# Reordering the ends of an attention and three weight splits in a three-layer fp32 kernel

## What was changed

Nothing is computed that was not computed before, and no product is left out. (1) The transposes of panel 3 move from behind the values panel to between its two halves on PE; on DVE the drains of these transposes move to between the second and the third product of the modulation weights. (2) PE no longer waits for all banks before the attention, but at steps 0, 2 and 4 for all but two, all but one, and all. (3) GpSimd waits for the transposes of panels 0 to 2 (12 of `xp_full`) before it loads the bias. (4) The first six of the eight groups of the output projection's first tile are issued within the attention's last six steps. (5) At g = 5 of both feed-forward heads ACT's split stands behind the relu, ahead of `high_half(4)`, instead of ahead of the stage at g = 6. (6) At the key compression DVE's split stands ahead of the blocks instead of behind them.

```diff
-A_WALK = [("p", 0), ("p", 1), ("x", 0), ("p", 2), ("x", 1), ("p", 3), ("x", 2), ("v", 0), ("x", 3)]
+A_WALK = [("p", 0), ("p", 1), ("x", 0), ("p", 2), ("x", 1), ("p", 3), ("x", 2), ("v", 0)]
+A_BANKS = {0: 2, 2: 1, 4: 0}
+A_OUT = 6
...
-            gp.wait_ge(sem("acc_free"), 4 + 4 * len(A_WALK))
+            gp.wait_ge(sem("xp_full"), 12)
...
-                    b = banks[m] if banks else bank()
-                    for k in range(nk):
+                    b = banks[m] if banks else begun if begun is not None and m == 0 else bank()
+                    for k in range(A_OUT if begun is not None and m == 0 else 0, nk):
...
+                    if between and half == 0:
+                        between()
...
+                        if s in A_BANKS:
+                            pe.wait_ge(sem("acc_free"), c("bank", -A_BANKS[s]))
...
+                elif kind == "v":
+                    panel_natural(lambda: turn_x(3))
...
-            pe.wait_ge(sem("acc_free"), c("bank"))
...
+            def first_out(k):
+
+                sl = c.base("slab") % 2
+                if k == 0:
+                    pe.wait_ge(sem("s_done"), NUA)
+                    wait(pe, "lo_done", c("slab", 1))
+                    out_bank.append(bank())
+                pe.wait_ge(sem("xo_lo"), k + 1)
+                three(out_bank[0][:], (w_hi[sl][:, 2 * k * P:(2 * k + 1) * P], w_lo[sl][:, 2 * k * P:(2 * k + 1) * P]),
+                      (h_hi[:, k, :], h_lo[:, k, :]), k == 0, False)
+
+            def beside_a(s):
+
+                side(SIDE_A, s, pair_a)
+                k = s - (NUA + 7 - A_OUT)
+                if k >= 0:
+                    first_out(k)
...
                             elif g == 6:
-                                split()
                                 s5_stage(1)
                             b = full(1 if g in (5, 7) else 0)
                             A(relu[:, g % 2, 0:HT], b[:, 0:HT], ACT.Relu).then_inc(sem("relu_done"), 1)
+                            if g == 5:
+                                split()
                             if g:
                                 high_half(g - 1, 1)
...
                 elif kind == "v":
-                    natural(lambda t, b: free(cp(a_v[:, t, p * 512:(p + 1) * 512], b[:])), 4)
+                    split()
+                    c.add("slab")
+                    ada(2, 0)
+                    c.add("bank", 4)
+                    turned_x(3)
+                    c.add("bank", -8)
+                    ada(2, 0)
+                    natural_end(lambda t, b: free(cp(a_v[:, t, p * 512:(p + 1) * 512], b[:])))
+                    c.add("bank", 4)
...
             V.engine_nop().then_inc(sem("gates_copied"), 1)
+            split()
             step(V.memset(bl[:], 0.0), V.memset(kblk[:], 0.0), V.memset(vblk[:], 0.0))
             blocks(0)
             split_blocks(0)
-            half(uT, 0)
+            half(uT, 0, begun=True)
```

More of the change, by code:

```diff
@@ L475, in three, with slab_t @@
                 return last
-            def slab_t(x, nk=KT, tiles=2, ready=None, first=True, final=True, after=None, banks=None, n=T):
+            def slab_t(x, nk=KT, tiles=2, ready=None, first=True, final=True, after=None, banks=None, n=T, begun=None):
                 s = c.base("slab") % 2
@@ L499, in _, with panel_natural @@
             H = tile_of(h_hi, h_lo)
-            def panel_natural():
+            def panel_natural(between=None):
                 bs = [bank() for _ in range(TT)]
@@ L571, in half_tiles, with tail @@
                     c.add("slab", 2)
-            def tail(x, ready=None):
+            def tail(x, ready=None, begun=None):
                 for s in range(2):
-                    slab_t(x, ready=ready if s == 0 else None)
+                    slab_t(x, ready=ready if s == 0 else None, begun=begun if s == 0 else None)
                 c.add("tails")
@@ L764, in _, with turn_x @@
             first_norm()
+            def turn_x(p):
+                pe.wait_ge(sem("qn_done"), TT * (p + 1))
+                for b in range(4):
+                    transposes([a_qn[:, p % 2, t, b * P:(b + 1) * P] for t in range(TT)], "xp_full")
             for kind, p in A_WALK:
@@ L767, in _ @@
                     first_panel()
-                elif kind != "x":
+                elif kind == "p":
                     panel_natural()
-                else:
-                    pe.wait_ge(sem("qn_done"), TT * (p + 1))
-                    for b in range(4):
-                        transposes([a_qn[:, p % 2, t, b * P:(b + 1) * P] for t in range(TT)], "xp_full")
-            pe.wait_ge(sem("acc_free"), c("bank"))
+                elif kind == "v":
+                    panel_natural(lambda: turn_x(3))
+                else:
+                    turn_x(p)
             def score_a(u):
@@ L790, in pair_a @@
                         (h_hi[:, k, t * P:(t + 1) * P], h_lo[:, k, t * P:(t + 1) * P]), True)
-            attention_a(score_a, value_a, lambda s: side(SIDE_A, s, pair_a))
-            tail(H, ready=("xo_lo", "xo"))
+            out_bank = []
+            def first_out(k):
[12 more added lines that the diff above has]
+                    first_out(k)
+            attention_a(score_a, value_a, beside_a)
+            tail(H, ready=("xo_lo", "xo"), begun=out_bank[0])
             ffn()
@@ L1940, in _, with turned_x @@
             ada_base[0] = c.base("ada")
+            def turned_x(p):
+                for i in range(4):
+                    dve.wait_ge(sem("xp_full"), 4 * p + i + 1)
+                    o = (a_qT if p < 2 else a_kT)[:, 4 * (p % 2) + i, :]
+                    free(ts_(o, ps_of(c)[:], aqk_g[:, p // 2:p // 2 + 1], HD ** -0.5 if p < 2 else 1.0, ALU.mult, ALU.mult))
+                    c.add("bank")
             for kind, p in A_WALK:
@@ L1951, in _ @@
                 elif kind == "v":
[L1952 to L1959 removed]
+                    split()
[6 more added lines that the diff above has]
+                    natural_end(lambda t, b: free(cp(a_v[:, t, p * 512:(p + 1) * 512], b[:])))
+                    c.add("bank", 4)
+                else:
+                    turned_x(p)
             ada_put()
@@ L2115, in _, with half @@
             free(V.engine_nop())
-            def half(tile, k, between=lambda: None):
-                split()
+            def half(tile, k, between=lambda: None, begun=False):
+                if not begun:
+                    split()
                 for m in range(2):
```

5 lines of the change are left out of this document (removed).

## The computation

```python
def chunked_relpos_attention(h, w_in, q_gain, k_gain, rel_bias, w_out):
    q, k, v = jnp.split(h @ w_in, 3, axis=-1)
    q = rms_norm(q.reshape(B, S, A_HEADS, A_HEAD_DIM), q_gain) * (A_HEAD_DIM ** -0.5)
    k = rms_norm(k.reshape(B, S, A_HEADS, A_HEAD_DIM), k_gain)
    ...
        s = jnp.einsum('bihd,bjhd->bhij', qc, kb).astype(jnp.float32) + bias
    ...
        p = jax.nn.softmax(s, axis=-1).astype(vb.dtype)
        return jnp.einsum('bhij,bjhd->bihd', p, vb)
    ...
    return o @ w_out

def squared_relu_mlp(h, w1, w2):
    return jnp.square(jax.nn.relu(h @ w1)) @ w2

def compress(kv_raw, pos, w1, w2):
    ...
    blocks = kv_raw[:, idx] + pos[None, None, :, None, :]
    ...
    return jax.nn.gelu(blocks @ w1) @ w2
```

## The kernel as it stood

| | us |
|---|---|
| time, median of 3 runs (lowest, highest) | 1819.48 (1816.9, 1821.91) |
| time of the profiled execution | 1814.58 |
| its span, first to last instruction | 1812.7 |
| PE busy | 1744.6 (96%) |
| DVE busy | 1175.0 (65%) |
| ACT busy | 665.9 (37%) |
| mean granted clock of TensorE | 0.994 |

### Its profile

How to read it: one execution, slowest core, us unless ns; L and a number is a source line. 1 busy time by engine, 2 the same in 40 slices (tenths; PEclk the granted TensorE clock), 3 DMA queues, 4 the chain that set the end, 5 groups by cost and what they waited for, 6 DMA issues and landing times.

```text
span 1812.7 us, 24294 instructions
## 1 busy us (share of the span) xinstructions
PE 1744.6 (96%) x9361; PEld 1439.4 (79%) x9361; DVE 1175.0 (65%) x2441; ACT 665.9 (37%) x1081; POOL 101.1 (6%) x194
## 2 busy tenths in 40 slices
PE   4998999999999999999999999999999999899999
PEld 3776769888888898888888888888888888666687
DVE  7777666876467655655454548874587478657564
ACT  4324673523232343233231325322323342366512
POOL 0001100001000100100000000010001100000000
PEclk9999999999999999999999999999999999989999
DMA  9354323436333534552323123445335422310351
GB/s 374 116 186 170 118 66 143 140 116 189 124 116 136 171 110 166 198 186 93 140 93 140 70 105 130 155 128 206 128 128 171 154 88 93 124 45 24 145 193 47
DMA packets 45471, 245.98 MB, mean 136 GB/s; under 512 B 6256, under 2 KB 6480, under 8 KB 27440
## 3 DMA queue, kind: packets, MB, share of 16 engines
q1 hardware_dynamic: 24848, 155.36, 23.9%
q0 software_dynamic: 20512, 89.11, 14.7%
HBM read 229.23 MB, written 15.22 MB: 135 GB/s over the span
## 4 chain that ended last, share of the span: by engine, by line
PE 78%; DVE 13%; ACT 4%; issue 2%; DMA 2%; SPq 0%; DVEq 0%; ACTq 0%
PE ps L474 68%; DVE w_lo L1485 3%; ACT w_hi L1058 1%; DMA ada_raw<-in_ada 1%; PE ps L810 1%; PE ps L943 1%; DVE ada_raw L1509 1%; DVE ada_first L1870 1%; PE ps L645 1%; DVE pre L1602 1%; PE ps L932 1%; PE ps L668 1%; PE ps L968 1%; PE ps L923 1%; PE ps L654 1%
## 5 line engine op out<-in xcount | busy, mean ns | idle before, releaser
L1485 DVE TENSOR_TENSOR w_lo<-w_raw,w_hi 128x2048 fp32r<-128x2048 f32 x136 | 311.6, 2291 | 140.7 <-ACT w_hi L1058 140.4
L1058 ACT ACTIVATE w_hi<-w_raw 128x2048 fp32r<-128x2048 f32 x136 | 260.1, 1913 | 352.3 <-PE ps L474 321.6
L474 PE MATMUL ps<-h_hi,w_hi 128*128 128x512 f32 (+1 forms) x1008 | 377.2, 374 | 8.4 <-DVE w_lo L1485 6.4
L474 PE MATMUL ps<-h_lo,w_hi 128*128 128x512 f32 (+1 forms) x1008 | 372.1, 369 | 0.0
L474 PE MATMUL ps<-h_hi,w_lo 128*128 128x512 f32 (+1 forms) x1008 | 371.9, 369 | 0.0
L474 PEld LDWEIGHTS ps<-h_hi,w_hi 128*128 128x128 f32 x1008 | 190.0, 189 | 43.1 <-DVE w_lo L1485 7.7
L474 PEld LDWEIGHTS ps<-h_hi,w_lo 128*128 128x128 f32 x1008 | 190.0, 188 | 32.0
L474 PEld LDWEIGHTS ps<-h_lo,w_hi 128*128 128x128 f32 x1008 | 190.1, 189 | 30.4
L474 PE MATMUL ps<-hid_hi,w_hi 128*128 128x512 f32 (+1 forms) x576 | 211.4, 367 | 0.0
L474 PE MATMUL ps<-hid_hi,w_lo 128*128 128x512 f32 (+1 forms) x576 | 210.6, 366 | 0.0
L474 PE MATMUL ps<-hid_lo,w_hi 128*128 128x512 f32 (+1 forms) x576 | 210.5, 366 | 0.0
(11 more groups left out here) (391 smaller groups left out, 2430.7 us busy)
## 6 DMA issues: line engine op xcount, KB each, us to landing
w_raw<-in_slabs SPq DMA_DIRECT2D x136, 1024.0 KB, 4.8
ada_raw<-in_ada POOLq DMA_DIRECT2D x104, 512.0 KB, 5.0
s_tables<-s_tab POOLq DMA_DIRECT2D x4, 2692.0 KB, 9.2
s_t<-s_tables POOLq DMA_DIRECT2D x4, 2692.0 KB, 9.9
ada_first<-in_ada SPq DMA_DIRECT2D x16, 512.0 KB, 15.1
a_bias<-in_a_bias POOLq DMA_DIRECT2D x16, 256.0 KB, 3.1
xT<-in_xT SPq DMA_DIRECT2D x4, 512.0 KB, 6.1
s_toeplitz<-KTp POOLq DMA_DIRECT2D x32, 64.0 KB, 3.3
```

The costliest lines, as they stand in the source:

```text
L474: last = mm(o, l, r, start=start and n == 0, stop=stop and n == 2)
L1058: A(w_hi[s][:], w_raw[:, s, :], ACT.Copy).then_inc(sem("hi_done"), 1)
L1485: tt(w_lo[s][:], w_raw[:, s, :], w_hi[s][:].bitcast(F32), ALU.subtract).then_inc(sem("lo_done"), 1)
```

## Forecast, written ahead of the run

TensorE, busy 1744.6 of 1812.7 us, was taken as the bound, leaving 68 us of standing to win from. Terms 4.9 + 1.9 + 2.1 + 1.0 = 9.9 off the median 1819.48 gave 1809.6 us, range 1804.5 to 1815.5.

## On the chip

The edit saved 0.68% of the run time.

| | before | after |
|---|---|---|
| median, us (lowest, highest), 5 runs each | 1819.48 (1814.78, 1822.29) | 1806.05 (1804.88, 1809.41) |
| profiled execution, us (its span) | 1814.58 (1812.7) | 1805.88 (1804.1) |
| mean granted clock of the profiled execution | 0.994 | 0.995 |

The ratio is 0.9932, with a 95% interval of 0.9921 to 0.9943: the change saves 13.4 us between the medians, but only 8.7 between the two profiled executions. The forecast was 9.9.

The account below looks back on a forecast made before the run.

Parts of the forecast that it names:

- all terms at their upper ends: Whole kernel: every term's gain at its upper bound, 12.3 us in all, giving 1807.2 us.
- Opening: Start of the attention: VectorE's second unit starts at 159.8 in place of 164.72, 4.9 us won; bounds 2.4 and 5.4.
- signs of being wrong: VectorE's weight-load wait behind 148.83 growing, a values' drain over 1.5 us after the panel's end, or time above 1815.5.
- Rival (a): Attention's opening: bias loads push the weight loads by 3.0 us, opening gives 2.4, in all 7.4, 1812.1 us; chance 0.14.
- End of the attention: Output projection: six groups moved ahead of the last value products win 1.9 us; bounds 0.6 and 3.3.
- Heads: Both feed-forward layers' heads: earlier ScalarE split shortens TensorE's pauses to 1.3 and 0.7, 2.1 us won; bounds 0 and 2.1.
- Nets: Compression nets: VectorE's earlier split wins 1.0 us despite a new 0.6 us wait; bounds -0.6 and 1.5.
- (b): Compression nets lose 0.6 us by the later blocks and win nothing back: 8.3 in all, 1811.2 us; chance 0.12.
- (c): Opening's gain is given back inside the attention, if something not started earlier sets the loop's pace: 5.0, 1814.5 us; chance 0.08.
- Rival (d): Slower: TensorE granted the lower clock after more pauses; 30 us more of it gives 1824.5 us; chance 0.03.

Follow-up runs that it names:

- x_slab: The kernel after the change, with the weight split of the attention's first step moved to step 10 on ScalarE and step 12 on VectorE; one execution, 1805.80 us.
- x_best: The kernel after, with later bias loads, the attention's first split at steps 10/12, five groups ahead (two, one, two), later VectorE head split, nets' fills before split; 1803.29 us.

## Afterwards

### Why the prediction was right, point by point

**Faster, by about that much.** The median of 1806.05 lies in the range, 3.6 us below the forecast of 1809.6. By place the sum was 9.2 for 9.9. That the median fell in the range was in part luck: the 13.4 us are more than the 12.3 that all terms at their upper ends give, and only the allowance for the scatter of the runs covered them.

**Opening, 4.9: 4.87.** The chain was the right one. The transposes' drains vanished in VectorE's wait, the bias was there in time, ScalarE's split ended at 157.68 and the second unit ran 28.0 us behind the panel instead of 33.3. That is 5.2 us for VectorE, of which TensorE got 4.87, so that the hit to a tenth is in part luck. Two details were off. I had the values' drains stay where they were; they came 0.8 us later behind late weight loads. And I named the split as what is late next; `x_slab` shows that TensorE's own 24 products are level with it, so that the term's upper end of 5.4 was all there was to have: even without the split it is 33.96 less 28.52, 5.4. Two of the signs of being wrong showed, weakly: VectorE's wait at the second weight load grew from 0.20 to 0.51, and the values' last drain ended 1.7 us behind the panel's last product (157.33 and 155.67), for 1.5 named.

**Rival (a)** was right in direction and wrong in size: weight loads land 0.45 us later on the mean, not 3.0, and the split hides nearly all of it. The Trainium skill, DMA: Bandwidth & Descriptors, section Queues, rings and completion order, says that on each DMA engine descriptors are consumed in ring order, and that a later one may still finish its write before an earlier one. The opening came out nearer to that rule than to the rival; the traces agree that tiles queued behind a load do not hold it up by the 3.0 us that one of them took, and show a delay of some tenths beside it, for which the section gives no size.

**End of the attention, 1.9: 1.3.** The mis-sized term. I priced a group at the 0.69 of an uninterrupted run and let a third of the delay fall into waits. A group that follows other work took 0.8 (259.62 to 260.43, behind the value products, is 0.81; the one behind it 0.69), and the last transposes came 2.05 us later against the opening's shift, not 1.4: none of the three groups' 2.07 fell into a wait. From there on TensorE has no wait at all, so no more waits were to be filled there. What was left is the dearer price of a group alone: the other grouping of `x_best` (two, one and two) won about 0.4 more.

**Heads, 2.1: 2.3.** VectorE's queue is what is late next, with pauses of 1.26 and 0.61 where 1.3 and 0.7 were named.

**Nets, 1.0: 0.8 against the trace of before**, with a new wait of 0.84 for 0.6. The loads were the reason, as argued; the trace of before happened to show the shortest wait for one, and against the mean of the four traces with the old order the gain is 1.6. Rivals (b) and (c) fell: the nets win, and from the first norm on the opening's gain is whole.

**From the sum to the median.** This is the step that failed: the forecast was 3.6 us too high, and the surplus over the places is 4.2 us (13.4 less 9.2). I took the sum off the median as if the 4.9 us between median and profiled run were the same in both kernels; after, they are 0.2. The traces account for some 2.2 us of that surplus: a longer wait for a load at the nets (0.8) and the lower clock behind the pauses of the opening and the first head (0.8 and 0.6). Where the rest comes from stays open. Rival (d) had the clock as a term of its own, which the sum left out, but with the wrong sign: I feared more stretches at the lower level, and the mean clock rose from 0.9909 to 0.9940.

### What to carry to other kernels

Where engines stand for two things in a row, an edit that removes one of them may show nothing in the time; look in the timeline for what it moved, and try both together before giving one up. Price a moved piece of work at what it costs between the work it lands in, and look which instruction another engine awaits before a long one is put ahead of it: one place later the same split paid. And when the profiled execution is the fastest of its kernel's runs, look for what the others have that it has not; here it was in part clock lost behind pauses and a longer wait for a load.

### What the runs showed of the hardware

A group of three products cost 0.69 us in a run of its kind and 0.81 behind other work. At one place a pause of 2.4 us was followed by a lower clock in two of five traces, and one of 1.26 or less in none of seven; the second head's pause of 1.78 was followed by none in five. So a pause that seems to cost only itself can cost 1.5 us more in other executions of the same program. Not every stretch at the lower clock costs time: one of 3.4 us at the nets cost nothing (54.33 and 54.44 us with it, 54.43 without), as later waits took it up. One load of 1 MB was waited for between 2.58 and 3.71 us at the same place in four traces.
